# A decoder layer on eight cores: three of a quarter's four compressed attention units go into its own sliding half, and a query job's two copies are put around an exponential

## What was changed

A compressed unit of quarter G was the step after the third step of the same head's selected unit in quarter G - 1 (after the first where units have three steps). Now only the one of head 0 is there, in the selected unit of head 3; those of heads 1 to 3 follow the second step (the first where units have three) of the sliding units of heads 0 to 2 in quarter G itself. Job "n" was the third job of its quarter; it is now put at the 21st step's share of the jobs, and the shares are split so that it falls on step 21 (counted from 0) of the quarter. The sliding half has 23 steps where G % 4 is not 0. On ScalarE the second copy of a query job goes after the next step's exponential.

```diff
--- before.py
+++ after.py
@@ -148,8 +148,8 @@
         acc = w % 2
         for pos, rs in enumerate(banks):
             step(seg, kind, G, hl, rs, pos == 0, pos == len(banks) - 1, acc)
-            if nxt is not None and pos == (0 if len(banks) == 3 else 2):
-                compressed(seg, nxt, hl, 1 - acc)
+            if nxt is not None and pos == (0 if len(banks) == 3 else 1 if kind == "w" else 2):
+                compressed(seg, *nxt, 1 - acc)
         w += 1
 
     for hl in range(4):
@@ -157,9 +157,10 @@
     for G in range(16):
         tg = G % 4
         for hl in range(4):
-            add(G, "w", G, hl, [(-1,), (0,), (-4, 1), (-3, 2), (-2, 3)] if tg else [(0,), (1, 3), (2,)])
+            add(G, "w", G, hl, [(-1,), (0,), (-4, 1), (-3, 2), (-2, 3)] if tg else [(0,), (1, 3), (2,)],
+                (G, hl + 1) if G and hl < 3 else None)
         for hl in range(4):
-            add(G, "s", G, hl, [(r,) for r in range(-4 * tg, 1)] + [(1, 3), (2,)], G + 1 if G < 15 else None)
+            add(G, "s", G, hl, [(r,) for r in range(-4 * tg, 1)] + [(1, 3), (2,)], (G + 1, 0) if G < 15 and hl == 3 else None)
     return segs
 
 
@@ -174,6 +175,14 @@
 
 def _g_index(G):
     return G - G // 4 - 1
+
+
+CHOSEN = 21
+
+
+def _until_chosen(G, jobs):
+
+    return int(jobs * CHOSEN / len(SEGS[G]) + 0.5)
 
 
 def _plan_jobs(segs):
@@ -203,7 +212,7 @@
         else:
             jobs += [("z", G, 0), ("z", G, 1)]
         if tg:
-            jobs.insert(2, ("n", G, 0))
+            jobs.insert(_until_chosen(G, len(jobs)), ("n", G, 0))
         by_seg[G] = jobs
     assert unit == 32
     out, count, quota = [], {}, []
@@ -211,6 +220,12 @@
         steps = segs.get(seg, [])
         total = sum(_parts(kind) for kind, _, _ in by_seg[seg])
         given = [(total * (i + 1)) // len(steps) // 4 * 4 for i in range(len(steps))]
+        if seg > 0 and seg % 4:
+
+            n_all = len(steps)
+            early = 8 * _until_chosen(seg, total // 8)
+            given = [early * (i + 1) // CHOSEN // 4 * 4 if i < CHOSEN else
+                     early + max(4, (total - early) * (i + 1 - CHOSEN) // (n_all - CHOSEN) // 4 * 4) for i in range(n_all)]
         if seg == -1:
 
             given = [16, 20, 24, 32]
@@ -725,7 +740,7 @@
                             PS[j.slot][64:128, :].rearrange("d (c a b e) -> d c a b e", a=4, b=2, e=2)[:, :, :, :, e]).then_inc(s_kco, 1)
         elif j.kind == "Q":
             for h in range(2):
-                scalar.activation(Q[0:64, 2 * j.b + h, tcols(j.a % 4)], PS[j.slot][64 * h:64 * h + 64, :], AF.Copy, scale=0.125).then_inc(s_q, 1)
+                act_query(j, h)
         elif j.kind == "K":
             scalar.copy(KWs[j.a % 2][0:64, tcols(j.b)], PS[j.slot][64:128, :]).then_inc(s_kw, 1)
         elif j.kind == "z":
@@ -740,6 +755,9 @@
             if j.i >= 2:
                 scalar.wait_ge(s_oa, j.i - 1)
             scalar.activation(sz[j.i % 2][:, :], PS[j.slot][:, :], AF.Tanh, scale=0.5).then_inc(s_st, 1)
+
+    def act_query(j, h):
+        scalar.activation(Q[0:64, 2 * j.b + h, tcols(j.a % 4)], PS[j.slot][64 * h:64 * h + 64, :], AF.Copy, scale=0.125).then_inc(s_q, 1)
 
     def act_front():
 
@@ -778,14 +796,22 @@
             scalar.activation(hids[e % 2][:, 0:NCMP], PS[e % 2][:, 0:NCMP], AF.Silu, bias=stat[:, 48 + e % 2:49 + e % 2]).then_inc(s_hid, 1)
 
     def act_attention():
-        pos = 0
+        pos, second = 0, None
         for s in STEPS:
 
             scalar.wait_ge(s_S, s.n + 1)
             P, bank = Pbs[s.n % 4], PS[s.n % 3]
             scalar.activation(P[:, 0:s.width], bank[:, 0:s.width], AF.Exp).then_inc(s_exp, 1)
+            if second is not None:
+                act_query(second, 1)
+                second = None
             while pos < len(DENSE) and DENSE[pos].n < s.n:
-                act_job(DENSE[pos])
+                if DENSE[pos].kind == "Q":
+                    scalar.wait_ge(s_job, DENSE[pos].k + 1)
+                    act_query(DENSE[pos], 0)
+                    second = DENSE[pos]
+                else:
+                    act_job(DENSE[pos])
                 pos += 1
         for j in DENSE[pos:]:
             act_job(j)
```

## The computation

```python
h = rmsnorm(x, norm_w); proj = h @ w_in          # 2048 tokens, D = 1024, 16 heads of 64, 4 key heads
y_a = short_conv_mixer(h_a, b_a, c_a, z_a, conv_w, conv_b) @ w_proj_a
# attention, per key head; the queries are scaled by 64 ** -0.5
kc, vc = compress_blocks(k_cmp), compress_blocks(v_cmp)          # 127 compressed keys
s_c   = q @ kc.T - slopes * dist_c
p_cmp = masked_softmax(s_c, dist_c >= 0);  o_cmp = p_cmp @ vc
imp   = sum over the 4 heads of the group of p_cmp @ overlap     # one number per token and block of 64 keys
imp   = where(forced, inf, where(j <= cur, imp, -inf))
top_val, top_idx = lax.top_k(imp, 8)                             # the blocks that the selected branch may see
o_slc = softmax over the keys of the chosen blocks, @ v_slc
o_win = softmax over the last 512 keys, @ v_win
o_b   = o_cmp * gate_0 + o_slc * gate_1 + o_win * gate_2
y_b   = (o_b * silu(z_b)) @ w_proj_b
out   = rmsnorm(x + (g0 * y_a + g1 * y_b) @ w_out)
```

## The kernel as it stood

| what | value |
|---|---|
| time, median of 3 runs | 1089.45 us (1089.33 to 1089.75) |
| the profiled execution, its time and its span | 1089.45 us, 1088.4 us |
| TensorE busy over the span | 1046.2 us, 96% |
| ScalarE, VectorE busy over the span | 681.1 us (63%), 550.4 us (51%) |
| TensorE busy, 250 to 310 us; 310 to 370; 370 to 430 | 57.33, 58.99, 59.47 of 60 us |
| TensorE busy, 430 to 490 us; 490 to 550; 550 to 610 | 57.17, 59.00, 59.47 of 60 us |
| TensorE waits on VectorE's `impt`, on its `O_st` copy (line 624) | 2.3 us in 2 times, 0.7 us once |
| one query copy on ScalarE (line 728) | 593 ns, two to a job |
| VectorE, mean of one: `u` product (875), taps (902, 905, 909) | 689; 774, 907, 834 ns |
| VectorE, mean of one: `sz` gate (853), `zsil` gate (845) | 686, 685 ns |

### One profiled run, no edit

One profiled execution on the slowest core, in us unless ns is written; L12 is line 12 of the kernel. 1 busy time (PEld: TensorE's weight loads), 2 busy tenths in 40 slices (PEclk: granted clock), 3 DMA queues, 4 the chain that ended last, 5 costly groups with the idle time before them and its releaser, 6 DMA issues.

```text
span 1088.4 us, 27718 instructions; the slowest of 8 cores (1084.7 to 1088.4 us)
## 1 busy us (share of the span) xinstructions
PE 1046.2 (96%) x9556; PEld 620.1 (57%) x9556; DVE 550.4 (51%) x1145; ACT 681.1 (63%) x1320; POOL 283.0 (26%) x335
## 2 busy tenths in 40 slices
PE   3999999999999999999999999999999999999997
PEld 1467766665666666666666566666554444444443
DVE  4754664544555554456454456756432333722237
ACT  3856778888787888877888866787761112311123
POOL 1300325050553240272604072453124000000000
PEclk9999999999999999999999999999999999999999
DMA  8982200021200201240210008120436916800006
GB/s 272 268 142 35 53 20 8 27 45 39 49 22 22 46 22 27 45 76 26 35 34 7 21 16 147 41 50 17 113 81 152 192 28 153 285 26 1 1 1 232
DMA packets 56318, 78.23 MB, mean 72 GB/s; under 512 B 21400, under 2 KB 40888, under 8 KB 55544
## 3 DMA queue, kind: packets, MB, share of 16 engines
q1 hardware_dynamic: 46392, 50.62, 15.9%
q0 software_dynamic: 9792, 25.84, 14.5%
HBM read 81.31 MB, written 16.78 MB: 90 GB/s over the span
## 4 chain that ended last, share of the span: by engine, by line
PE 91%; DMA 2%; issue 2%; ACT 2%; DVE 1%; POOL 1%; SPq 0%; DVEq 0%; POOLq 0%; ACTq 0%
PE psb L703 20%; PE psb L512 20%; PE psb L596 14%; PE psb L624 9%; PE psb L478 9%; PE psb L673 5%; PE psb L499 5%; PE psb L487 3%; PE psb L599 2%; DMA s_wraw<-w_att 1%; PE psb L585 1%; PE psb L618 1%; PE psb L601 1%; DMA s_xt<-x 1%; ACT s_Q L728 1%
## 5 line engine op out<-in xcount | busy, mean ns | idle before, releaser
L786 ACT ACTIVATE s_Pb<-psb 128x512 bf16<-128x512 f32 (+1 forms) x928 | 492.1, 582 | 147.5 <-PE psb L596 56.1
L624 PEld LDWEIGHTS psb<-s_V,s_Pb 128*128 128x128 bf16 x3296 | 196.4, 97 | 126.6 <-issue 16.3
L512 PE MATMUL psb<-s_hT,s_wc 128*128 128x512 bf16 x1024 | 263.4, 379 | 0.0
L624 PE MATMUL psb<-s_V,s_Pb 128*128 128x65 bf16 x3296 | 239.8, 193 | 8.5 <-ACT s_Pb L786 5.3
L596 PE MATMUL psb<-s_Q,s_KS 102*128 102x512 bf16 (+3 forms) x576 | 192.0, 345 | 0.0
L1127 POOL TENSOR_TENSOR s_prod<-s_O_st,s_coef 128x768 f32<-128x768 f32 x64 | 96.3, 1505 | 279.6 <-DVE s_coef L998 279.6
L512 PEld LDWEIGHTS psb<-s_hT,s_wc 128*128 128x128 bf16 x1024 | 94.4, 97 | 80.3 <-issue 0.7
L478 PE MATMUL psb<-s_hT,s_wa 128*128 128x512 bf16 x512 | 129.4, 386 | 1.1 <-DVE s_hT L914 1.1
L703 PE MATMUL psb<-s_hT,s_wt 128*128 128x512 bf16 x512 | 120.9, 379 | 0.1
L596 PE MATMUL psb<-s_Q,s_KW 102*128 102x384 bf16 (+2 forms) x384 | 100.0, 287 | 0.6 <-issue 0.6
L987 DVE COPY s_O_st<-psb 128x260 f32<-128x260 f32 x128 | 54.5, 425 | 82.8 <-PE psb L624 81.3
(11 more groups left out here) (125 smaller groups left out, 1366.7 us busy)
## 6 DMA issues: line engine op xcount, KB each, us to landing
s_xt<-x SPq DMA_DIRECT2D x16, 512.0 KB, 13.1
s_wc<-w_conv POOLq DMA_DIRECT2D x32, 256.0 KB, 7.5
s_wt<-w_tail POOLq DMA_DIRECT2D x16, 512.0 KB, 17.7
s_xr<-x SPq DMA_DIRECT2D x16, 512.0 KB, 6.4
out<-s_os SPq DMA_DIRECT2D x15, 512.0 KB, 4.1
s_wa<-w_att POOLq DMA_DIRECT2D x11, 512.0 KB, 6.8
scr_a<-s_oas SPq DMA_DIRECT2D x32, 128.0 KB, 1.8
scr_b<-s_obt SPq DMA_DIRECT2D x16, 256.0 KB, 2.5
```

Of the source, the lines that this page charges most:

```text
L512: mm = tensor.matmul(bank[:, :], wc[s][:, k, :], hT[:, k, tcols(j.b)], start=(k == 0), stop=(k == 7))
L624: mm = tensor.matmul(acc[:, i * 65:(i + 1) * 65], P[:, at:at + 128], V2s[s.g % 2][:, p.kt, vb, :], start=(s.first and p.off == 0 and i == ...
L786: scalar.activation(P[:, 0:s.width], bank[:, 0:s.width], AF.Exp).then_inc(s_exp, 1)
```

## Measured

New time over old: 1.0327, so slower.

The changed kernel is slower: the ratio to the kernel before is 1.0327, with a 95% interval of 1.0309 to 1.0346. Its undisturbed runs took 1124.94 and 1125.17 us against 1089.33 to 1089.75 us before; two further runs of it (1293.15 and 1150.0 us), in which one die ran at a lower clock, are left out, and so is one run of the kernel before at 1137.02 us. The prediction was 1101 us.

The account below looks back on a forecast made before the run. The prediction took TensorE to bound attention: from 1089 us, less 8 us of saved waits, plus 20 us of new waits at the first selected score (24 less 4), about 1101 us, between 1085 and 1113 us.

Parts of the forecast that it names:

- TensorE bounds attention, and about 8 us of its waits can be saved: In attention, TensorE is busy nearly always; moving compressed units saves about 6 us of its waits, split query copies about 2.
- The choice is ready at about step 20, just before the transpose: In the sliding half, VectorE's 3.0 us chain from the fourth unit, ending at step 16, finishes before the transpose at 21.
- A wait at the first selected score of 2, 1.7 and up to 4 us for G % 4 = 1, 2 and 3, 24 us in all: TensorE waits there for VectorE's late copies, queued behind convolution work; less in the last three quarters, about 24 us.
- a schedule that gives way: Deduction of 4 us from the about 24 us of TensorE waits at the first selected score, leaving 20 us.
- The strongest way to the other side, a backlog done before step 21: VectorE clears its backlog early, late choices cost TensorE tenths, 8 us saved outweigh them: about 1084 us; chance of faster 0.20.

## Looking back

### Why the prediction was right on the direction and wrong on the size

The forecast was 1101 us, between 1085 and 1113; the changed kernel took 1124.94 us. In what follows the choice is VectorE's choice of key blocks, its transpose the small matmul on TensorE, and the first selected score the first matmul that needs VectorE's copy of it.

**The main cause is the place of the transpose of the choice, more than the place of the compressed units as such.** At step 21 of a sliding half of 23 steps its read-out and copy stand in VectorE's program order behind taps and gates of the convolution, and TensorE reaches the first selected score two steps later. With the split query copies alone the kernel took 1084.6 us; with the transpose put late besides, also two steps ahead, and all units left in their old place it took 1125.2 us, as much as with the whole change, with 23.2 us of waits at the first selected score and none for the choice. With two units moved and the transpose five steps earlier it took 1093.2 us, where the same units with the late transpose took 1120.6 (a single run). With the whole change kept and only the convolution's taps of those steps put behind the copies it took 1106.7 us, so the place of these taps in VectorE's order is about half of the loss.

One thing moved together with the transpose in these runs: the dense shares are cut at its step, which leaves the two or three steps after it without dense matmuls, so TensorE has less to do before the first selected score. My estimate of that part is at most some 12 us of the 40: one group of four dense matmuls, 1.02 us in the trace, in each of 12 quarters. No run shows it alone.

**TensorE bounds attention, and about 8 us of its waits can be saved: held, but by two terms that missed in opposite ways.** 9.9 us of waits went. With the split query copies alone the kernel took 1084.6 us, 0.6% less than before, and the 5.3 us of waits on exponentials were all but gone, where I had put 2 us; the moved units took a further 4.6 us from waits on VectorE's bank and `impt` read-outs (6.5 to 1.9 us), where I had put 6. That the sum came near is in part luck.

**The choice is ready at about step 20, just before the transpose: missed.** This is the first step that failed. TensorE waited 10.0 us in 11 quarters for it, where I had none. The chain from read-out to choice, 3.0 us in the selected half before, took 4.4 us in a quarter with G % 4 = 3 (413.95 to 418.38 us): one addition of it, `impm`, went from 0.29 to 1.38 us while GpSimd was at work on the quarter before, and another took 0.64 for 0.29. I carried a duration from a stretch where GpSimd was idle into one where it is busy. Yet this step is not the main cause of the loss: with the choice early and the transpose late the 10.0 us went to zero and the time by only 4.3 us, as half of the wait moved to the first selected score.

**A wait at the first selected score of 2, 1.7 and up to 4 us for G % 4 = 1, 2 and 3, 24 us in all: right in mechanism, 17.2 us measured there.** In the first three quarters with G % 4 = 2 it was 1.5 to 1.8 us, in those with 3 it was 3.1 to 3.2 us, and in the last three quarters 0.4, 1.7 and 1.0 us. With G % 4 = 1 TensorE met the same backlog a step earlier, at a dense bank that VectorE had not read (1.7 us each, 5.1 in all). All new waits together are 34.6 us, so the 4 us that I took off "for a schedule that gives way" were wrong in sign: the wait for the choice came on top.

**No term for TensorE itself being slower: missed.** TensorE was busy 12.1 us longer for the same matmuls. In two quarters with waits of some 4.8 us within 6.6 us its granted clock was 0.66 over ten us, and eight matmuls of 256 columns took 1.91 us for 1.03; in a third quarter with such waits it did not fall. The clock is not all of it. By the means of the slowest cores, 0.987 over 1123.9 us against 0.995 over 1088.4 us, some 9 us of full speed were not granted (14.6 less 5.4, an estimate), and with the taps behind the copies, at 0.995 as before the change, TensorE was still busy 6.1 us longer than before. What the rest is stays open. My sum took a wait to cost its own length.

Put together: I added 24 us of waits, took off 4 and 8, and came to 12 us. Measured were 24.6 us of waits at the first selected score and the dense banks, 10.0 for the choice, 12.1 of longer busy time, less 9.9 saved: 36.8 us, against 35.5 us of the span. The two terms that I put at nothing, 10.0 and 12.1 us, are most of the miss.

**The strongest way to the other side, a backlog done before step 21: did not occur.** In the quarter at 413 to 424 us VectorE worked without a gap over 0.2 us from the fourth unit's read-out to the copies.

### What to carry to other kernels

Where a result must pass through an in-order engine to reach a deadline of the bounding engine, count what stands ahead of it in that order, with what each of those items itself waits for, not the engine's busy share: VectorE was at 49% here. When a producer is moved, ask separately how many steps its read-out still has before the deadline: here the transpose was eight steps or more ahead of the first selected score and ended two ahead, for a few us saved elsewhere. A wait of the bounding engine can cost more than its length, as 23.4 us of added idle time came with 12.1 us of longer busy time. A change made of two parts is worth timing by parts: the split query copies were a gain of 6 us that the other part hid.

### What the runs showed of the hardware

VectorE's additions of two SBUF tiles took longer where a GpSimd instruction had begun ahead of them. Timeline of GpSimd in the changed kernel, one of its multiplies:

```profile
415.74 1.52 POOL L1153 TENSOR_TENSOR s_prod<-s_O_st,s_coef 128x768 f32<-128x768 f32 x1
```

The `impm` addition that started at 416.03 us ended at 417.41, 0.15 us after this multiply ended, and took 1.38 us; over the twelve of the kernel it took 0.29 to 1.38 us with a median of 0.79. Five of the twelve began 0.3 us after such a multiply, and these took 1.37 or 1.38 us; the two that began with no GpSimd instruction running took 0.29 us. Before the change, when it ran in the selected half, it took 0.29 us in all twelve. The product that reads PSUM and one small SBUF tile (it writes `impt`) took 0.29 us in every case in both kernels. The Trainium skill's page "SBUF — State Buffer", section "Who interferes with whom", says that a VectorE instruction with two SBUF inputs contends with a GpSimd instruction that reads SBUF, and that issue order decides which of the two blocks; the trace agrees, with 1.38 us for 0.29.
